# The first eight gate products of each block's merge made in the block's post stage and the next norm

## The chip, the cores and the metric

The program runs on the 8 cores of one Trainium2 chip. Each core takes one prompt of 2048 positions and 16 of the 128 sample sequences of 4 positions; the cores exchange nothing. The metric is the device time of the slowest core in microseconds (us), the median of the runs. One profiled execution stands beside it; its rows are of its slowest core, core 0.

A core has TensorE (PE: matmuls, with a queue of its own for weight loads), VectorE (DVE), ScalarE (ACT: activations, from tables that it loads), GpSimd (POOL) and SyncE (SP); the last two only issue DMAs here. Every engine runs its instructions in the order in which they stand and waits for others by semaphores.

## The reference

One layer of a decoder with two branches, HGRN2 and RWKV-7. What the change touches is the merge behind the branches:

```python
h = _rmsnorm(x, norm_mix_g)
u = jnp.einsum('btd,dc->btc', h, w_in)
u_a, u_b = u[..., :A_COLS], u[..., A_COLS:A_COLS + B_COLS]
u_g = u[..., A_COLS + B_COLS:]
o_a, s_a_new = _hgrn2_branch(u_a, lb, hgrn_norm_w, s_a)
o_b, s_b_new = _rwkv7_branch(u_b, u_b_prev, s_b, ...)
y_a = o_a.astype(x.dtype) @ w_a_out
y_b = o_b.astype(x.dtype) @ w_b_out
gate_a = jax.nn.sigmoid(u_g[..., :D_MODEL])
gate_b = jax.nn.sigmoid(u_g[..., D_MODEL:])
x = x + (gate_a * y_a + gate_b * y_b) @ w_out
h2 = _rmsnorm(x, norm_mlp_g)
x = x + jnp.square(jax.nn.relu(h2 @ w_up)) @ w_down
```

D_MODEL is 1024, each branch is 512 wide, the MLP 4096. A final norm follows. The gates u_g need h alone; y_a and y_b need the branches' outputs.

## The kernel before

A core cuts its prompt into 4 blocks (0 to 3) of 512 positions, 4 tiles each; the sample rows are a group of 64 (SAMPLE). For each group there is a *branch*: the norm, the projections (HGRN's f, q, g, then v), the transposes of k~ and the state steps of HGRN, the projections of RWKV with their mixing (h1), 4 tiles with their chain, and the post stage, which centres and normalises RWKV's output and writes it to `oT` (L999 on TensorE). And there is a *dense* part (`pe_dense`, L1128): the merge (L1155), the product with w_out (L1167, "o"), the norm of the MLP with its transposes (L1177), and twice up (L1189) and down (L1205), then the final norm, which VectorE makes in four operations (L1883).

`first_period` runs the branches of block 0 and the sample. Then come three periods: the branch of block b (1 to 3) beside the dense part of block b - 1. Both are generators. `run_period` (L223) gives the dense generator 0.59 of a step for each part of the branch (a part may count for up to 2). A branch has some 168 such parts, so that a period has 99 steps for the dense part, which has 95: 16 of the merge, 8 of o, 3 empty ones, 4 transposes, 64 of up and down (a down product is two steps). What is left is run at the period's end. The tail is the dense part of block 3 beside the sample's. Each engine runs the same generators, so one table of credits orders all of them; nothing else decides the order.

The merge works in 8 columns of 128 (`dj`). A column has two steps (s = 0 for HGRN, 1 for RWKV). Each is a gate product of 8 matmuls on hT, an output product of 4 on oT, a tanh by ScalarE (L1506, `mg_act.ta/.tb`) from the gate's bank into `ta` or `tb`, and an operation of VectorE (L1842, `m1`, `m2`) that multiplies it with the output's bank; after the second, L1845 adds both into `mT`. The banks are three (5, 6, 7), in turn, and a product waits for whoever reads the bank's content of three uses ago. Ahead of the merge TensorE waits for the last down product's add of the block before (`xr5`) and for `oTa` and `oTb` of its own block, that is for the end of the branch.

The weights of the dense part come in 26 pieces through a ring of 4 (`yring`), issued by SP in one queue (L589): a piece is asked for when the one four places earlier has been used. Piece dj holds the columns of the merge, those of the gates and those of the outputs. ScalarE issues the ring of the branch.

The post stage on TensorE: four times a product that centres (L1012), one of bonuses (L1013) and a sum of squares (L1015, "var"); then Ln and Exp by ScalarE (L1441, L1442); then four times rs (L1023) and g (L1024), and for each three operations of VectorE (L1769, L1770, L1772), of which the last writes oT. The norm of the next block begins on ScalarE when the last of these is done: four squares (L1228), Ln and Exp (L1231, L1232), VectorE's scaling (L1564), TensorE's transposes (L711), ScalarE's copies into hT (L1238).

Of the kernel before, what the change touches and what calls it, by code (L numbers as in the profile page):

```python
# [240 lines left out]
def build_nc(known):  # L241
# [18 lines left out]
    with contextlib.ExitStack() as st:  # L260
# [242 lines left out]
        def y_done(b, p):  # L503
# [707 lines left out]
        def pe(e):  # L1211
# [3 lines left out]
            for b in range(1, NBLK):  # L1215
                run_period(pe_branch(e, GR[b]), pe_dense(e, GR[b - 1]))
            for _ in together(pe_dense(e, GR[NBLK - 1]), pe_dense(e, GR[SAMPLE])):
                pass
# [275 lines left out]

        def act_dense(e, g):
            b, n, r = g.id, g.n, g.rows
            T, M = range(len(g.tiles)), YS if g.is_s else Y
            bank = itertools.cycle(M.banks)
# [3 lines left out]
            for dj in range(8):  # L1502
                for s, (t, name) in enumerate(((M.ta, "mg_act.ta"), (M.tb, "mg_act.tb"))):
                    if dj >= 2:
                        e.wait_ge(*on("mT", b, dj - 2))
                    e.activation(t[dj % 2][:, 0:n], pst[next(bank)][:, 0:n], AF.Tanh, bias=0.0, scale=0.5)._wait_ge(*on("mg_mm", b, 4 * dj + 2 * s)).then_inc(*inc(name, b, dj))  # L1506
                    next(bank)
# [38 lines left out]
        def act(e):  # L1546
# [26 lines left out]
        def dve_hgrn(e, g):  # L1573
# [61 lines left out]
            for i in T:  # L1635
# [195 lines left out]

        def dve_dense(e, g):
            b, n, r = g.id, g.n, g.rows
            T, M = range(len(g.tiles)), YS if g.is_s else Y
            bank = itertools.cycle(M.banks)
            _, r3, _, r5 = M.small
            for dj in range(8):
                ta, tb = M.ta[dj % 2][:, 0:n], M.tb[dj % 2][:, 0:n]
                for s, (t, act_step, dve_step) in enumerate(((ta, "mg_act.ta", "m1"), (tb, "mg_act.tb", "m2"))):
                    next(bank)  # L1840
                    e.wait_ge(*on(act_step, b, dj))
                    e.scalar_tensor_tensor(t, t, 1.0, pst[next(bank)][:, 0:n], ALU.add, ALU.mult)._wait_ge(*on("mg_mm", b, 4 * dj + 2 * s + 1)).then_inc(*inc(dve_step, b, dj))  # L1842
# [131 lines left out]
```

## Time and profile before

| | us |
|---|---|
| median of 3 runs | 1807.29 (1805.58 to 1886.67) |
| the profiled execution | 1804.87 |
| its span on the slowest core (core 0) | 1803.3 |
| spans of the other cores | 1790.6 to 1800.6 |
| TensorE busy | 1461.6 (81%) |
| VectorE busy | 843.9 (47%) |
| ScalarE busy | 725.9 (40%) |
| mean granted clock of TensorE, core 0 | 0.857 of 2.4 GHz |

The chain that ended last lies 64% on TensorE, 16% on VectorE and 9% on ScalarE, with 7% issue. In the execution shown the first period and its end take until about 415 us; then the periods of blocks 1, 2 and 3 start at about 415, 801.5 and 1183.6 us and the tail at 1562.6. In a timeline a row is a run of like instructions on one engine: its start, how long it was, its line and operation, its count, and in brackets how long the engine stood idle before it and what ended that. An x8 or x7 of 128x512 is one product of eight (some records of matmuls are missing). A row's length includes the last matmul's way through the array; the next run starts earlier than its end. A row of busy times by stretch gives the stretch and its length, then busy us (and instructions) of TensorE, its weight loads, VectorE, ScalarE and GpSimd, then the granted clock as a share of 2.4 GHz, the DMA share and GB/s. A matmul of 0.38 us in rows runs at 2.4 GHz, one of 0.6 at 1.2.

### The profile page before, as it was taken

How to read it: one execution, taken by the hardware profiler on the slowest of the kernel's cores; microseconds unless marked ns; L12 is line 12 of the kernel's file. 1: busy time of each engine (PE TensorE's matmuls, PEld its weight loads, DVE VectorE, ACT ScalarE, POOL GpSimd, SP SyncE). 2: the span in 40 equal slices, each digit the busy share in tenths (PEclk: the TensorE clock that was granted, in tenths of full speed). 3: DMA queues.
4: the chain of work that ended last, by engine and by line, in shares of the span. 5: the costliest groups of instructions: out<-in, count | busy, mean ns of one | idle time of the engine just before them, and what ended most of it. 6: DMA issues, size and time to landing. Idle time of an engine off the chain costs nothing.

```text
span 1803.3 us, 33348 instructions; the slowest of 8 cores (1790.6 to 1803.3 us)
## 1 busy us (share of the span) xinstructions
PE 1461.6 (81%) x13248; PEld 739.6 (41%) x13424; DVE 843.9 (47%) x1517; ACT 725.9 (40%) x1340; POOL 47.6 (3%) x92
## 2 busy tenths in 40 slices
PE   3667577788979788889889789879797888898994
PEld 2322466643433344424433345334343454344442
DVE  2456752534275734343457444352657344443232
ACT  3635555124366323343556234333664243324021
POOL 1000000000000000010000000000000000100000
PEclk9767555568989899989979899979898999898997
DMA  9965711145983457553413132344211131442231
GB/s 196 188 189 133 178 48 19 25 123 134 200 214 117 124 134 165 153 184 111 149 47 119 47 118 72 117 144 165 77 71 59 61 118 60 160 147 94 94 140 53
DMA packets 60837, 214.15 MB, mean 119 GB/s; under 512 B 20624, under 2 KB 29200, under 8 KB 44176
## 3 DMA queue, kind: packets, MB, share of 16 engines
q1 hardware_dynamic: 44384, 126.19, 20.6%
q0 software_dynamic: 12272, 58.56, 16.0%
q10 hardware_dynamic: 4032, 27.26, 4.4%
q8 instruction: 112, 1.84, 0.4%
q14 instruction: 37, 0.30, 0.1%
HBM read 198.13 MB, written 48.44 MB: 137 GB/s over the span
## 4 chain that ended last, share of the span: by engine, by line
PE 64%; DVE 16%; ACT 9%; issue 7%; DMA 2%; DVEq 0%; SPq 0%; ACTq 0%; POOL 0%; POOLq 0%
PE ps L1205 13%; PE ps L1189 11%; PE ps L1155 9%; PE ps L735 5%; PE ps L849 4%; PE ps L1167 3%; PE ps L946 2%; PE ps L1077 1%; PE ps L827 1%; PE ps L818 1%; PE ps L934 1%; PE ps L922 1%; DMA sb_xring<-wbfx 1%; PE ps L1023 1%; PE ps L1012 1%
## 5 line engine op out<-in xcount | busy, mean ns | idle before, releaser
L1189 PE MATMUL ps<-sb_hT,sb_yring 128*128 128x512 bf16 x972 | 253.2, 403 | 8.1 <-issue 5.9
L1205 PE MATMUL ps<-sb_yring,sb_ary 128*128 128x512 bf16 x964 | 229.9, 383 | 14.2 <-issue 7.7
L1868 DVE TENSOR_TENSOR sb_ary<-sb_ary 128x512 bf16<-128x512 f32 x128 | 87.9, 689 | 140.9 <-ACT sb_ary L1530 140.9
L1530 ACT ACTIVATE sb_ary<-ps 128x512 f32<-128x512 f32 x128 | 76.1, 597 | 186.6 <-PE ps L1189 186.3
L1189 PEld LDWEIGHTS ps<-sb_hT,sb_yring 128*128 128x128 bf16 x1024 | 95.9, 102 | 123.8 <-issue 37.4
L1205 PEld LDWEIGHTS ps<-sb_yring,sb_ary 128*128 128x128 bf16 x1024 | 93.7, 98 | 116.0 <-issue 17.1
L1155 PE MATMUL ps<-sb_hT,sb_yring 128*128 128x512 bf16 x499 | 127.3, 397 | 6.9 <-DVE sb_oT L1772 4.0
L1842 DVE SCALAR_TENSOR_TENSOR sb_ary<-sb_ary,ps 128x512 f32<-128x512 f32 x64 | 44.0, 688 | 186.8 <-PE ps L1155 184.9
L1879 DVE TENSOR_TENSOR sb_ary<-sb_ary,ps 128x512 f32<-128x512 f32 x64 | 44.0, 688 | 138.8 <-PE ps L1205 138.8
L1737 DVE TENSOR_TENSOR sb_arx<-ps,sb_arx 128x512 bf16<-128x512 f32 x80 | 55.1, 688 | 91.2 <-PE ps L946 90.8
L1407 ACT CAST sb_arx<-ps 128x512 bf16<-128x512 f32 x80 | 46.7, 584 | 123.7 <-PE ps L934 123.5
L735 PE MATMUL ps<-sb_hT,sb_xring 128*128 128x512 bf16 x340 | 84.5, 387 | 8.6 <-ACT sb_hT L1238 3.9
L849 PE MATMUL ps<-sb_hT,sb_xring 128*128 128x512 bf16 x321 | 80.7, 399 | 2.2 <-DVE sb_arx L1670 0.8
L1155 PEld LDWEIGHTS ps<-sb_hT,sb_yring 128*128 128x128 bf16 x512 | 50.3, 101 | 67.2 <-issue 16.6
L1155 PE MATMUL ps<-sb_oT,sb_yring 128*128 128x512 bf16 x253 | 67.6, 390 | 0.2
L1506 ACT ACTIVATE sb_ary<-ps 128x512 f32<-128x512 f32 x64 | 38.2, 597 | 71.7 <-PE ps L1155 71.6
L1167 PE MATMUL ps<-sb_yring,sb_ary 128*128 128x512 bf16 x249 | 61.6, 398 | 2.5 <-DVE sb_ary L1845 1.5
L946 PE MATMUL ps<-sb_arx 64*64 64x64 bf16 x1280 | 42.0, 206 | 18.0 <-ACT sb_arx L1407 17.2
L1724 DVE TENSOR_TENSOR sb_arx<-ps,sb_cst 128x512 bf16<-128x512 f32 x64 | 41.3, 686 | 29.8 <-PE ps L922 29.0
L735 PEld LDWEIGHTS ps<-sb_hT,sb_xring 128*128 128x128 bf16 x352 | 34.2, 99 | 48.8 <-issue 10.7
L849 PEld LDWEIGHTS ps<-sb_hT,sb_xring 128*128 128x128 bf16 x336 | 34.0, 103 | 45.8 <-issue 11.7
L946 PEld LDWEIGHTS ps<-sb_arx 64*64 64x64 bf16 x1280 | 32.6, 119 | 38.4 <-issue 37.9
(414 smaller groups left out, 2464.6 us busy)
## 6 DMA issues: line engine op xcount, KB each, us to landing
sb_yring<-wbf SPq DMA_DIRECT2D x54, 1024.0 KB, 4.9
sb_xring<-wbfx ACTq DMA_DIRECT2D x24, 1024.0 KB, 5.9
sb_yring<-wy POOLq DMA_DIRECT2D x18, 1024.0 KB, 11.8
wbf<-sb_yring SPq DMA_DIRECT2D x18, 1024.0 KB, 6.5
sb_yring<-wbf SPq DMA_DIRECT2D x24, 768.0 KB, 4.9
sb_ary<-xp POOLq DMA_DIRECT2D x16, 512.0 KB, 6.3
y_p<-sb_ary POOLq DMA_DIRECT2D x16, 512.0 KB, 3.6
sb_yring<-wy POOLq DMA_DIRECT2D x8, 768.0 KB, 9.6
```

The costliest lines, as they stand in the source:

```text
L735: m = e.matmul(pst[K.x[s % 2]][:, 0:n], w[:, k, j * 128:(j + 1) * 128], h[:, k, 0:n], start=k == 0, stop=k == 7)
L849: m = e.matmul(pst[K.x[i % 2]][:, 0:w], W[:, k, c:c + 128], h[:, k, 0:w], start=k == 0, stop=k == 7)
L946: m = e.matmul(Q[rs, o], Ln[rs, par, 0, q, :], R[rs, par * 4 + q, :], start=True, stop=True)
L1155: m = e.matmul(p, w(at, k), rhs, start=k == 0, stop=k == ng - 1)
L1167: m = e.matmul(p, M.mT[:, k, i * 128:i * 128 + r], wo[:, k, :], start=k == 0, stop=k == 7)
L1189: m = e.matmul(p, wu[:, k, (fb % 4) * 128:(fb % 4 + 1) * 128], h[:, k, 0:n], start=k == 0, stop=k == 7)
L1205: m = e.matmul(p, M.aT[:, k, i * 128:i * 128 + r], wd[k // 8][:, k % 8, :], start=k == 0, stop=k == 15)
L1407: e.copy(slot(LM, 0), p8(Q))._wait_ge(*on("inv.qa", b, i, lev)).then_inc(*inc("inv_act.Ln", b, i, lev))
L1530: e.activation(M.rl[s % 2][:, 0:n], pst[next(bank)][:, 0:n], AF.Relu)._wait_ge(*on("up_mm", b, s)).then_inc(*inc("rl", b, s))
L1737: e.tensor_tensor(Rn[R0].rearrange("p h c -> p (h c)"), P[lev % 2][R0, :], R[R0].rearrange("p h c -> p (h c)"), ALU.add)._wait_ge(*on("inv ...
L1842: e.scalar_tensor_tensor(t, t, 1.0, pst[next(bank)][:, 0:n], ALU.add, ALU.mult)._wait_ge(*on("mg_mm", b, 4 * dj + 2 * s + 1)).then_inc(*in ...
L1868: e.tensor_tensor(M.aT[:, s % 16, 0:n], rl, rl, ALU.mult)._wait_ge(*on("rl", b, s)).then_inc(*inc("aT", b, s))
```

## The change

Blocks 1 to 3 make the gates of their first four columns, eight products, apart from the outputs: `pe_gates` is a third generator, whose steps are chained behind the dense part of the block before. What the period's credit doesn't reach is carried to the front of the next period (`early`), or, after block 3, made in one run ahead of the tail. `act_gates` does the same for the tanh; `dve_gates` has eight empty steps, to keep the engines' credits alike. The tanh results need a place until the outputs come: columns 0 and 1 have ta and tb, column 2 the upper half of mT, column 3 the buffers `rl` of the up stage. The gates wait for `xr5` of the block before and for their piece of the ring, not for oT. In the merge the first eight steps are then output products alone. Block 0 and the sample keep their order.

```diff
-def run_period(branch, dense):
-    credit = 0.0
+def run_period(branch, dense, gates):
+    credit, parts = 0.0, itertools.chain(dense, gates)
     for room in branch:
         credit += (room or 1.0) * DENSE_PER_PART
         while credit >= 1.0:
-            next(dense, None)
+            next(parts, None)
             credit -= 1.0
     for _ in dense:
         pass

+def later_periods(branch, gates, dense, g):
+    early = iter(())
+    for b in range(1, NBLK):
+        parts = itertools.chain(early, dense(g[b - 1]))
+        early = gates(g[b])
+        run_period(branch(g[b]), parts, early)
+    for _ in early:
+        pass
+    for _ in together(dense(g[NBLK - 1]), dense(g[SAMPLE])):
+        pass
...
+        gates_ahead = lambda g: 4 if 0 < g.id < NBLK else 0
+        late = Y.mT[:, 4:8, :].rearrange("p k c -> p (k c)").bitcast(F32)
+        Y.gate = [(Y.ta[0], Y.tb[0]), (Y.ta[1], Y.tb[1]), (late[:, 0:512], late[:, 512:1024]), (Y.rl[0], Y.rl[1])]
+        def gate_at(g, dj, s):
+            M = YS if g.is_s else Y
+            return Y.gate[dj][s] if dj < gates_ahead(g) else (M.ta, M.tb)[s][dj % 2][:, 0:g.n]
+        def bank_use(g, dj, s, gate):
+            G = gates_ahead(g)
+            if dj < G:
+                return 2 * dj + s if gate else 2 * G + 2 * dj + s
+            return 4 * dj + 2 * s + (0 if gate else 1)
...
+        def pe_gate(e, g, dj, s):
...
+            W, at = y_piece(b, dj), 1024 * s
+            if k0 >= 3:
+                e.wait_ge(*on(*before[k0 - 3]))
+            for k in range(8):
+                m = e.matmul(pst[bank_at(g, k0)][:, 0:n], W[:, at + k * 128:at + k * 128 + 128], hT_of(g)[:, k, 0:n], start=k == 0, stop=k == 7)
+            m.then_inc(*inc("gt_mm", b, 2 * dj + s))
+
+        def pe_gates(e, g):
+            for dj in range(gates_ahead(g)):
+                for s in range(2):
+                    if dj == 0 and s == 0:
+                        e.wait_ge(*on("xr5", g.id - 1, 1, 1, len(GR[g.id - 1].tiles) - 1))
+                    if s == 0:
+                        e.wait_ge(*y_in(g.id, dj))
+                    pe_gate(e, g, dj, s)
+                    yield
...
             for dj in range(8):
                 e.wait_ge(*y_in(b, dj))
                 W = y_piece(b, dj)
-                w = lambda at, k: W[:, at + k * 128:at + k * 128 + 128]
-                for s, (ng, at, src, freed) in enumerate(((8, 0, h, ("mg_act.ta", b, dj)), (4, 2048, 0, ("m1", b, dj)), (8, 1024, h, ("mg_act.tb", b, dj)), (4, 2560, 4, ("m2", b, dj)))):
...
+                for s in range(2):
+                    if dj >= gates_ahead(g):
+                        pe_gate(e, g, dj, s)
+                    k0, at = bank_use(g, dj, s, False), 2048 + 512 * s
+                    if k0 >= 3:
+                        e.wait_ge(*on(*used[k0 - 3]))
+                    for k in range(4):
+                        m = e.matmul(pst[bank_at(g, k0)][:, 0:n], W[:, at + k * 128:at + k * 128 + 128], O[:, 4 * s + k, 0:n], start=k == 0, stop=k == 3)
+                    m.then_inc(*inc("mg_mm", b, 2 * dj + s))
+                    yield
...
+        def act_gates(e, g):
+            for dj in range(gates_ahead(g)):
+                for s in range(2):
+                    act_gate(e, g, dj, s)
+                    yield
...
+        def dve_gates(e, g):
+            for _ in range(2 * gates_ahead(g)):
+                yield
```

What follows shows it in the order of the instructions, lines as numbered in either kernel. The first place is TensorE's queue from the last bonus product of the post stage of block 1. Before:

```order
L1013 MATMUL ps<-sb_arx,sb_cst 128x512
L1015 MATMUL ps<-sb_arx,sb_cstf 8x512
L1023 MATMUL ps<-sb_arx,sb_cstf 128x512
L1024 MATMUL ps<-sb_arx,sb_wgu 128x512
L1023 MATMUL ps<-sb_arx,sb_cstf 128x512
L1024 MATMUL ps<-sb_arx,sb_wgu 128x512
L1023 MATMUL ps<-sb_arx,sb_cstf 128x512
L1024 MATMUL ps<-sb_arx,sb_wgu 128x512
L1023 MATMUL ps<-sb_arx,sb_cstf 128x512
L1024 MATMUL ps<-sb_arx,sb_wgu 128x512
L1155 MATMUL ps<-sb_hT,sb_yring 128x512 x8
L1155 MATMUL ps<-sb_oT,sb_yring 128x512 x4
```

and in the changed kernel from the last var (L1046; one gate product, L1163, stands in front of it):

```order
L1046 MATMUL ps<-sb_arx,sb_cstf 8x512
L1163 MATMUL ps<-sb_hT,sb_yring 128x512 x8
L1054 MATMUL ps<-sb_arx,sb_cstf 128x512
L1055 MATMUL ps<-sb_arx,sb_wgu 128x512
L1054 MATMUL ps<-sb_arx,sb_cstf 128x512
L1055 MATMUL ps<-sb_arx,sb_wgu 128x512
L1163 MATMUL ps<-sb_hT,sb_yring 128x512 x8
L1054 MATMUL ps<-sb_arx,sb_cstf 128x512
L1055 MATMUL ps<-sb_arx,sb_wgu 128x512
L1054 MATMUL ps<-sb_arx,sb_cstf 128x512
L1055 MATMUL ps<-sb_arx,sb_wgu 128x512
L1163 MATMUL ps<-sb_hT,sb_yring 128x512 x32
```

L1015 is now L1046, L1023 and L1024 are L1054 and L1055, and L1155 is L1163 for gates and L1206 for outputs. Three gate products stand inside the post and four more right behind it; the eighth is between the transposes of the norm.

The second place is the same queue in the post stage of block 2, from the first rs product. Before, it read as the first fence does. In the changed kernel:

```order
L1054 MATMUL ps<-sb_arx,sb_cstf 128x512
L1055 MATMUL ps<-sb_arx,sb_wgu 128x512
L1054 MATMUL ps<-sb_arx,sb_cstf 128x512
L1055 MATMUL ps<-sb_arx,sb_wgu 128x512
L1255 MATMUL ps<-sb_yring,sb_ary 128x512 x8
L1054 MATMUL ps<-sb_arx,sb_cstf 128x512
L1055 MATMUL ps<-sb_arx,sb_wgu 128x512
L1054 MATMUL ps<-sb_arx,sb_cstf 128x512
L1055 MATMUL ps<-sb_arx,sb_wgu 128x512
L1255 MATMUL ps<-sb_yring,sb_ary 128x512 x8
L1163 MATMUL ps<-sb_hT,sb_yring 128x512 x24
L742 MATMUL ps<-sb_cst,sb_arx 128x128 x8
```

L1255 is the down product (L1205 before), of which two half products more (L1255 x8 each) stand around the last var. The down products of block 1 that stood ahead of the post stage are now inside it, and the gates of block 2 behind it. In post 3 it is the same, with four more half products and all eight gates after it.

The third place is ScalarE's queue where the v products of block 2 begin (CAST is the copy of v; then Ln and a scaling for the decay; the pair at the end is Exp). Before:

```order
L1255 DMA sb_xring<-wbfx 128x2048
L1506 ACTIVATE sb_ary<-ps 128x512
L1279 CAST sb_arx<-ps 128x512
L1285 ACTIVATE sb_arx<-sb_arx,sb_pv 128x512
L1288 ACTIVATE sb_arx<-sb_arx,sb_pv 128x512
L1279 CAST sb_arx<-ps 128x512
L1285 ACTIVATE sb_arx<-sb_arx,sb_pv 128x512
L1288 ACTIVATE sb_arx<-sb_arx,sb_pv 128x512
L1293 ACTIVATE sb_arx<-sb_arx 128x512
L1294 ACTIVATE sb_arx<-sb_arx 128x512
```

and changed:

```order
L1302 DMA sb_xring<-wbfx 128x2048
L1543 ACTIVATE sb_ary<-ps 128x512
L1326 CAST sb_arx<-ps 128x512
L1332 ACTIVATE sb_arx<-sb_arx,sb_pv 128x512
L1335 ACTIVATE sb_arx<-sb_arx,sb_pv 128x512
L1543 ACTIVATE sb_ary<-ps 128x512
L1326 CAST sb_arx<-ps 128x512
L1332 ACTIVATE sb_arx<-sb_arx,sb_pv 128x512
L1335 ACTIVATE sb_arx<-sb_arx,sb_pv 128x512
L1340 ACTIVATE sb_arx<-sb_arx 128x512
L1341 ACTIVATE sb_arx<-sb_arx 128x512
```

L1506 is now L1543, the tanh of a gate; L1279, L1285, L1288, L1293 and L1294 are L1326, L1332, L1335, L1340 and L1341. One tanh now stands behind the first Ln, and three more follow in front of, between and behind the next pairs of Exp. In block 3 it is the same. The queues of SP and GpSimd have the same DMAs in the same order.

## Rows read from the trace of the kernel before

**Rows 1.** Busy us per engine in two periods; PEclk is TensorE's granted clock.

```profile
801.50:1183.60 382.10, 328.09 (x2918) 155.83 (x2966) 185.90 (x311) 165.31 (x291) 6.35 (x12) 0.91 0.30 105
1183.60:1562.60 379.00, 324.34 (x2921) 154.47 (x2969) 186.95 (x312) 164.93 (x290) 3.45 (x6) 0.92 0.26 93
```

**Rows 2.** TensorE's and SP's timeline, post of block 1: start, length, [idle before <-releaser].

```profile
782.38 45.51 SPq L589 DMA_DIRECT2D sb_yring<-wbf  x5
...
784.89 1.02 PE L1015 MATMUL ps<-sb_arx,sb_cstf 128*8 128x512 f32 x2 [0.47 <-ACT sb_arx L1436]
...
788.57 1.87 PE L1023 MATMUL ps<-sb_arx,sb_cstf 8*128 8x512 f32 x2 [2.65 <-ACT sb_arx L1442]
...
801.50 3.57 PE L1155 MATMUL ps<-sb_hT,sb_yring 128*128 128x512 bf16 x8 [2.01 <-DVE sb_oT L1772]
...
806.20 1.89 PE L1155 MATMUL ps<-sb_hT,sb_yring 128*128 128x512 bf16 x8
807.93 1.03 PE L1155 MATMUL ps<-sb_oT,sb_yring 128*128 128x512 bf16 x4
```

**Rows 3.** VectorE's timeline, post of block 1 and the norm behind it.

```profile
787.19 4.87 DVE L1883 SCALAR_TENSOR_TENSOR sb_ary<-sb_ary,sb_small,sb_pbc 128x1024 f32<-128x1024 f32 x4 [2.03 <-ACT sb_small L1544]
...
791.98 0.68 DVE L1769 TENSOR_TENSOR sb_arx<-sb_arx,ps 128x512 f32<-128x512 f32 x1
...
800.50 0.75 DVE L1772 SCALAR_TENSOR_TENSOR sb_oT<-sb_arx,sb_pv,ps 128x512 bf16<-128x512 f32 x1
...
816.59 2.47 DVE L1564 SCALAR_TENSOR_TENSOR sb_arx<-sb_arx,sb_small,sb_pbc 128x1024 bf16<-128x1024 f32 x2
```

**Rows 4.** ScalarE's timeline, the same stretch.

```profile
787.58 0.63 ACT L1442 ACTIVATE sb_arx<-sb_arx 8x512 f32<-8x512 f32 x1
...
801.34 1.06 ACT L1228 ACTIVATE sb_arx<-sb_arx 128x1024 bf16<-128x1024 f32 x1 [13.13 <-DVE sb_oT L1772]
...
803.55 1.28 ACT L1506 ACT_TABLE_LOAD   x1
...
810.28 0.20 ACT L1232 ACTIVATE sb_small<-sb_small 128x4 f32<-128x4 f32 x1
```

**Rows 5.** Busy us and granted clock: post of block 1, the norm, state stage of block 2.

```profile
787.00:802.00 15.00, 10.10 (x13) 2.48 (x15) 13.44 (x16) 1.83 (x4) 4.25 (x8) 0.56 0.58 216
...
802.00:824.00 22.00, 17.77 (x95) 8.42 (x96) 9.70 (x11) 14.90 (x22) 0.00 (x0) 0.91 0.36 135
...
890.00:932.00 42.00, 32.27 (x186) 14.99 (x187) 23.75 (x33) 20.34 (x36) 0.00 (x0) 0.72 0.10 36
```

**Rows 6.** TensorE's timeline: first projections of blocks 2 and 3.

```profile
822.96 1.89 PE L735 MATMUL ps<-sb_hT,sb_xring 128*128 128x512 bf16 x7 [1.30 <-ACT sb_hT L1238]
...
1207.77 2.81 PE L735 MATMUL ps<-sb_hT,sb_xring 128*128 128x512 bf16 x7 [3.92 <-DMA sh_p<-sb_arx]
```

**Rows 7.** TensorE's timeline: behind the v products, and a wait in the state stage.

```profile
889.53 0.61 PE L752 MATMUL ps<-sb_cst,sb_arx 128*128 128x128 bf16 x8 [3.06 <-DVE sb_arx L1590]
...
908.12 0.32 PE L790 MATMUL ps<-sb_arx,sb_Shb 128*128 128x64 bf16 x4 [1.56 <-ACT sb_Shb L1312]
```

**Rows 8.** ScalarE's timeline beside the v products of block 2; first row a tanh.

```profile
867.19 0.60 ACT L1506 ACTIVATE sb_ary<-ps 128x512 f32<-128x512 f32 x1 [1.13 <-PE ps L1155]
...
874.09 0.59 ACT L1279 CAST sb_arx<-ps 128x512 bf16<-128x512 f32 x1 [1.99 <-PE ps L744]
874.70 1.28 ACT L1285 ACT_TABLE_LOAD   x1
875.99 0.81 ACT L1285 ACTIVATE sb_arx<-sb_arx,sb_pv 128x512 f32<-128x512 f32 x1
...
879.77 0.62 ACT L1293 ACTIVATE sb_arx<-sb_arx 128x512 f32<-128x512 f32 x1
```

**Rows 9.** TensorE's timeline, start of the tail.

```profile
1561.80 1.03 PE L1112 MATMUL ps<-sb_cstf,sb_Hr 128*64 128x128 f32 x4 [1.90 <-DVE sb_oT L1772]
1562.63 3.62 PE L1155 MATMUL ps<-sb_hT,sb_yring 128*128 128x512 bf16 x8
```

More of the change, by code:

```diff
@@ L1123, in build_nc @@
         tile_steps = lambda g: (None, None, None, 0) if g.is_s else range(4)
+        def pe_gate(e, g, dj, s):
+            b, n, k0 = g.id, g.n, bank_use(g, dj, s, True)
+            before = {bank_use(g, d, t, gate): (("mg_act.ta", "mg_act.tb")[t] if gate else ("m1", "m2")[t], b, d) for d in range(8) for t in range(2) for gate in (True, False)}
+            W, at = y_piece(b, dj), 1024 * s
[13 more added lines that the diff above has]
+                    yield
         def pe_dense(e, g):
@@ L1214, in pe @@
             first_period(*(functools.partial(f, e) for f in (pe_norm, pe_hgrn, pe_h1, pe_rwkv)), GR[0], GR[SAMPLE])
[L1215 to L1218, printed above, removed]
+            later_periods(*(functools.partial(f, e) for f in (pe_branch, pe_gates, pe_dense)), GR)
         def act_norm(e, g):
@@ L1497, in act_dense @@
             T, M = range(len(g.tiles)), YS if g.is_s else Y
-            bank = itertools.cycle(M.banks)
+            bank = itertools.islice(itertools.cycle(M.banks), 32, None)
             if b == 0:
@@ L1502, in act_dense @@
             for dj in range(8):
[L1503 to L1507, printed above, removed]
+                for s in range(2):
+                    if dj >= gates_ahead(g):
+                        if dj >= 2:
+                            e.wait_ge(*on("mT", b, dj - 2))
+                        act_gate(e, g, dj, s)
                     yield
@@ L1834, in dve_dense @@
             T, M = range(len(g.tiles)), YS if g.is_s else Y
-            bank = itertools.cycle(M.banks)
+            bank = itertools.islice(itertools.cycle(M.banks), 32, None)
             _, r3, _, r5 = M.small
             for dj in range(8):
[L1838 to L1842, printed above, removed]
+                for s in range(2):
+                    t = gate_at(g, dj, s)
+                    e.wait_ge(*on(("mg_act.ta", "mg_act.tb")[s], b, dj))
+                    e.scalar_tensor_tensor(t, t, 1.0, pst[bank_at(g, bank_use(g, dj, s, False))][:, 0:n], ALU.add, ALU.mult)._wait_ge(*on("mg_mm", b, 2 * dj + s)).then_inc(*inc(("m1", "m2")[s], b, dj))
                     if s:
                         e.wait_ge(*on("m1", b, dj))
-                        e.tensor_tensor(M.mT[:, dj, 0:n], ta, tb, ALU.add)._wait_ge(*on("m2", b, dj)).then_inc(*inc("mT", b, dj))
+                        e.tensor_tensor(M.mT[:, dj, 0:n], gate_at(g, dj, 0), t, ALU.add)._wait_ge(*on("m2", b, dj)).then_inc(*inc("mT", b, dj))
                     yield
```

30 lines of the change are left out of this document (9 added, 21 removed).

## The prediction

> **What bounds the kernel now.** I read the busy times of four stretches first [rows 1]. TensorE is busy 328.1 of 382.1 us in the second period and 324.3 of 379.0 in the third, VectorE under half: the kernel is bound by TensorE wherever there is work in its queue, and loses time where the order written in the code makes it wait. So what a reordering can give is idle time of TensorE and time at the lower of its clocks, and it must be looked for place by place.
>
> The timeline of TensorE in the post stage of block 1 [rows 2] shows one such place. Between the last sum of squares (784.89) and the first merge product (801.50) it waits 2.65 us for the exponential of ScalarE and 2.01 us for the last oT. VectorE sets the pace there [rows 3]: it spends 4.87 us on the final norm of the block before (L1883), starts L1769 only at 791.98 and ends the last oT at 801.25. ScalarE has nothing between 788.2 and 801.3 [rows 4]. The granted clock is 0.56 in these 15 us against 0.91 in the next 22 [rows 5]: TensorE falls to its lower level (1.2 GHz) at its 2.65 us wait, and the first merge product of eight takes 3.57 us where one at 2.4 GHz takes 1.89 [rows 2]. Posts 2 and 3 read alike, 382.1 and 760.4 us later.
>
> In the norm behind it TensorE waits for transposes and copies, the last time 1.30 us [rows 6], and ScalarE sets the pace: four squares, broken by a tanh of the merge that has to wait for its slow product and for a table load of 1.28 us, until 810.48 [rows 4]. From there VectorE and TensorE take 12.5 us until the first projection at 822.96.
>
> **The change part by part.** A product of eight (a gate, a projection, half of a down product) costs 1.73 us (806.20 to 807.93 [rows 2]), an output product of four half of that, 0.87. None is added or removed; 8 gates of each of blocks 1 to 3 move. They go at the end of the dense parts, and the credit of 0.59 per branch part is unchanged: a period has room for 99 parts where the dense of a block has 95. So only post 1 receives gates (three inside it and five around the norm). From then on everything dense runs 4 parts later in period 2 and 8 later in period 3: posts 2 and 3 are filled with four half down products each, and block 3 hands 4 half products and all 8 gates to the tail. Copies and adds move with them. SP's and POOL's queues keep their order; of the ring's pieces, 0 and 1 are fetched before post 1, and 2 and 3 are issued at 782.38 [rows 2], while the first gate that reads piece 2 stands behind all four rs products.
>
> *Post 1.* The gate in front of the last sum of squares costs 1.73 less the 0.47 wait there, +1.3. Behind it ScalarE has tanh, then Ln: it must load the table for tanh, and again for Ln, 2 x 1.28 + 0.6 = 3.2 us later than now. But VectorE is on its 4.87 us until 791.98 anyway, which covers all but about 1 us. At 2.4 GHz oT is 0.6 us later. At 1.2 GHz the gate between the second and third rs product takes 3.45 us and holds rs: 4.4 us. I take +2.
>
> *Norm 2.* No table load and no slow product stand between the squares any more; VectorE has its four scalings (2 x 1.24 in one row [rows 3]) in one run. ScalarE: 1.5 (product and tanh of the fourth gate) + 4.2 (squares) + 1.2 (two tanh) + 1.7 (load, Ln, Exp) = 8.6 us; scalings, transposes and the last copy 4.9 + 0.6 + 1.0 + waits = 7.2, and 0.7 to the projection: 16.5 for 21.7 us. **-5**, with 9.5 us of dense work in it for 13.0.
>
> *Projections and v products of block 2.* Before, 11 merge parts (2.6 us) and 4 o parts (1.73) beside 16 products: 35.5 + 27.7 us and 3.1 of idle [rows 7]. Now 7 outputs and 8 merge parts: 26.9 + 27.7. But four of the merge parts now stand beside the Ln and Exp of the decay, in one queue of ScalarE. The trace has one table load there (874.70, 1.28 us, and the next activation at 875.99 [rows 8]); with tanh, Ln, tanh, Ln, tanh it becomes six. Walked through row by row (copy 0.59, Ln and scaling 0.81 each, Exp 0.62, tanh 0.60), ScalarE ends at 21.9 us from the first v product and the k~ transposes start at 22.9, for 15.6 us now; TensorE has 15.6 of work in it. So 7.3 us idle for 3.4: saved 8.6, lost 3.9, **-4.5**. The switches are hidden by nothing: ScalarE was already full there.
>
> The Trainium skill prices such a switch higher: "ScalarE: Activation LUTs", section "What ACT_TABLE_LOAD costs", adds a drain of 1380 ns to the load of 1283 ns. The row agrees on the load, and shows no drain, the next instruction starting 10 ns behind it. By this rule of the Trainium skill the ten extra loads of the two v stages would cost another 14 us and the sum would end at 1805; I give that 0.02, taken out of the chance of the lockstep below, which ends on the same side.
>
> *State stage and h1 of block 2.* Four o parts move into waits of TensorE on VectorE and ScalarE (1.56 us is one [rows 7]; TensorE is busy 32.3 of these 42 us), and the clock of 0.72 there, some 23 us at the lower level [rows 5], should rise: -4. The norm of the MLP moves from there into h1, where transposes stand in place of up products: +1. **-3**.
>
> *Post 2.* The final norm of VectorE (4.87) now comes behind the post, so L1769 starts when rs is there, 2 us earlier, and four half products (6.9 us) stand in the gaps. At 2.4 GHz that makes -2; at 1.2 GHz the one in front of the third rs makes it +3. Between them, nearer to -2, as the gap at which the clock fell is now filled: **-0.5**. (The 6.9 us are work that block 2's state stage took over; this balances.)
>
> *Norm 3.* The squares wait for the last down product and its add, and VectorE runs the final norm beside them; hidden. TensorE's first projection waits for sh_p (3.92 us [rows 6]), 5 us behind the fourth scaling as now: **-2.5**.
>
> *Period 3.* Projections and v: 3 gates, 8 outputs, 4 merge parts, 22.5 for 35.5, less 4.1 of idle: **-9**. Behind it +17.3 (4 merge and 4 more o parts) - 13.8 (8 half products out of the tile stage) - 4 (state) + 3 (h1 has fewer products to put into VectorE's time) - 0.5 (post 3) = **+2**.
>
> *Tail.* It starts with 4 half products (6.9), waits 0.7 for their add, and keeps the clock up where it was low until 1567 (-2.2); the outputs of blocks 3 and the sample then want 3 x 0.68 us of VectorE a pair and the sample's three small ones besides, slightly more than TensorE takes, +0.5. **+6**; its first products now are slow ones [rows 9].
>
> Sum: 2 - 5 - 4.5 - 3 - 0.5 - 2.5 - 9 + 2 + 6 = -14.5. The profiled execution took 1804.9 us (span 1803.3), so 1790.4; the median of the runs is 2.4 higher, and I say 1791.
>
> **The rivals.** *The clock falls in all three posts as now* (chance 0.18). For it: in rows 5 it stayed low although TensorE counts as busy 10 of 15 us. Against: its fall came with the 2.65 us wait, which is filled. Then post 1 is 2.4 us longer, posts 2 and 3 3.5 each, and the tail keeps its 2.2: -14.5 + 11.6, **1802**.
>
> *ScalarE and the banks go in lockstep in the v stages* (0.12), slower than before. Each tanh waits for a gate, the gate for a bank that VectorE frees, VectorE for the tanh before, all in order behind the block's own work. If each of the four merge parts takes 1.28 + 0.6 + 2.7 (four of VectorE's operations of 0.68 in front) + 1.73 + 0.87 = 7 us and more, instead of the 4 to 5 that I walked through, the stage reaches 32 us. It decides from about 7 us a part: twice +9 on 1791, **1809**.
>
> *The fillers do more than I let them* (0.15): posts 2 and 3 at 2.4 GHz, -3, the stretch around the state stage of blocks 2 and 3 at 2.4 GHz, of whose 23 slow us a quarter is TensorE's own pace, another -6, and the v stage's idle no longer than now, -4: **1778**.
>
> *The change only shifts idle time* (inside the forecast's 0.55, at its upper end): the credit is unchanged, and what post and norm gain the v stage and the tail give back.
>
> **How the numbers follow.** Forecast 0.55 (1784 to 1798), clock 0.18, more 0.15, lockstep 0.12. The likeliest is 1791. The range reaches to 1777 and 1807, which leaves out most of the lockstep case and the far end of the good one. Over 2% is about what a measurement of this kernel can tell from no change, 36 us: faster by that needs every case of the good rival and more, 0.04; slower 0.02.
>
> **What would show it.** In the profile after: the wait of 2.65 us at L1442 gone; table loads at Ln of the decay three per block for one; between post and first projection 16 to 17 us for 21.7; the k~ transposes idle 7 us in blocks 2 and 3; clock in post 2 over 0.8; the tail (first output product to end) not shorter. It is wrong if the v stage is longer than 30 us, or if oT of post 2 ends later, counted from its first centred product, than the 30.4 us of now.

## The result and the profile after

The changed kernel takes 1798.46 us (median of 10 runs, 1790.77 to 1802.86), the kernel before 1809.57 us beside it. The ratio is 0.9938, 95% interval 0.9921 to 0.9954: about 11 us faster, within 2%. The profiled execution took 1800.87 us, on core 7 (span 1799.3); TensorE is busy 1469.7 us of it. The rows of after are of core 7, whose post 1 starts 1.57 us later than that of core 0 in the rows before.

What follows goes by stages. Each number of the table is worked out from the records of one execution: the time from the first record of a stage's line to that of the next stage's, as the mean of the eight cores (in parentheses the standard deviation of the cores, where it is over 1; for "until post 1" it is up to 5.5 and not printed). The stages start at: projection L735 (766 after), v product L744 (775), k~ transpose L752 (783), first up-projection of RWKV's mixing L849 (880), its last, post L1012 (1043), end of the last oT L1772 (1825). "Shift" and the last two columns are experiments told below.

| stage | before | after | shift only | late tanh | room 1.678 |
|---|---|---|---|---|---|
| until post 1 | 768.4 | 765.9 | 766.5 | 765.8 | 767.7 |
| post 1 | 30.4 | 34.8 | 30.4 | 29.9 | 29.9 |
| norm 2 | 22.4 | 16.9 (1.1) | 15.5 | 14.6 | 18.2 |
| projections 2 | 49.2 | 37.1 | 49.2 | 37.1 | 44.0 |
| v 2 | 17.3 | 24.8 | 24.8 | 24.8 | 17.3 |
| state 2 | 38.5 (1.5) | 35.7 (1.3) | 35.6 | 35.9 | 41.6 |
| h1 2 | 50.3 | 46.9 | 46.9 | 46.7 | 50.5 |
| tiles 2 | 170.6 | 170.3 | 169.6 (1.4) | 168.6 (1.3) | 170.0 |
| post 2 | 30.4 | 28.0 | 29.1 | 29.3 | 29.9 |
| norm 3 | 24.7 | 22.8 | 22.6 (1.3) | 22.0 | 21.2 |
| projections 3 | 50.3 | 33.2 | 43.5 | 33.8 (1.1) | 46.3 |
| v 3 | 17.3 | 24.8 | 24.8 | 24.8 | 17.3 |
| state 3 | 38.4 | 47.8 (1.6) | 47.4 (2.6) | 47.7 (1.6) | 39.2 (1.1) |
| h1 3 | 50.1 | 49.9 | 49.7 | 49.8 | 50.6 |
| tiles 3 | 167.8 (1.3) | 167.5 (2.1) | 168.0 (2.1) | 167.6 (1.1) | 170.2 |
| post 3 | 30.4 | 28.6 | 29.2 (1.2) | 29.6 (1.2) | 29.9 |
| tail | 241.1 | 250.9 (1.4) | 248.5 | 251.2 (2.4) | 233.3 (1.3) |
| sum | 1797.5 | 1786.2 | 1801.1 | 1779.2 | 1777.0 |

"Norm 2" is the norm of block 2, "h1 2" the projections of its RWKV, "tiles 2" its four tiles, "post 2" its post stage. Until post 1 both kernels run the same code, and the 2.5 us between them are what executions differ by; from post 1 on the change brings -8.8 us. It gives in norms and projections and takes in post 1, the v stages, the state stage of block 3 and the tail.

Post 1, timeline of TensorE on core 7; it answers to [rows 2]:

```profile
785.84 1.89 PE L1163 MATMUL ps<-sb_hT,sb_yring 128*128 128x512 bf16 x8
787.66 1.02 PE L1046 MATMUL ps<-sb_arx,sb_cstf 128*8 128x512 f32 x2
788.61 1.90 PE L1163 MATMUL ps<-sb_hT,sb_yring 128*128 128x512 bf16 x8
793.48 1.15 PE L1054 MATMUL ps<-sb_arx,sb_cstf 8*128 8x512 f32 x2 [2.96 <-ACT sb_arx L1489]
794.56 0.61 PE L1055 MATMUL ps<-sb_arx,sb_wgu 128*128 128x512 bf16 x1
795.09 2.07 PE L1054 MATMUL ps<-sb_arx,sb_cstf 8*128 8x512 f32 x2
```

The wait for the exponential is not gone, it is 2.96 us for 2.65, and behind it rs runs at the lower clock (2.07 us). ScalarE shows why, [rows 4] of after:

```profile
786.91 1.28 ACT L1599 ACT_TABLE_LOAD   x1
788.21 0.20 ACT L1599 ACTIVATE sb_small<-sb_small 128x4 f32<-128x4 f32 x1
788.44 0.20 ACT L1600 ACTIVATE sb_small<-sb_small 128x4 f32<-128x4 f32 x1
788.67 1.28 ACT L1543 ACT_TABLE_LOAD   x1
789.96 0.60 ACT L1543 ACTIVATE sb_ary<-ps 128x512 f32<-128x512 f32 x1
790.58 1.28 ACT L1488 ACT_TABLE_LOAD   x1
791.87 0.59 ACT L1488 ACTIVATE sb_arx<-ps 8x512 f32<-8x512 f32 x1
792.49 0.63 ACT L1489 ACTIVATE sb_arx<-sb_arx 8x512 f32<-8x512 f32 x1
```

VectorE covers most of that, as [rows 3] let one expect, but not the slow gate between rs products:

```profile
788.76 4.87 DVE L1939 SCALAR_TENSOR_TENSOR sb_ary<-sb_ary,sb_small,sb_pbc 128x1024 f32<-128x1024 f32 x4 [2.03 <-ACT sb_small L1600]
794.66 0.69 DVE L1822 TENSOR_TENSOR sb_arx<-sb_arx,ps 128x512 f32<-128x512 f32 x1 [1.03 <-PE ps L1054]
...
802.27 0.69 DVE L1822 TENSOR_TENSOR sb_arx<-sb_arx,ps 128x512 f32<-128x512 f32 x1 [2.81 <-PE ps L1054]
```

L1822 starts 22.2 us into the post for 21.1 before (+1.1), and then waits 2.81 us: together the +3.9 of this core (+4.4 as the mean of the cores).

In posts 2 and 3, half down products stand in the same places and ScalarE has no tanh. Busy times of four stretches (post 1, norm 2, post 2 and post 3 of after), to hold against the 0.56 of [rows 5]:

```profile
772.50:806.70 34.20, 30.77 (x95) 9.96 (x94) 17.67 (x22) 15.92 (x26) 4.24 (x8) 0.90 0.58 220
806.70:822.80 16.10, 10.30 (x65) 5.25 (x63) 5.56 (x5) 13.22 (x20) 0.00 (x0) 0.89 0.01 1
1137.70:1165.70 28.00, 27.53 (x89) 8.92 (x87) 13.35 (x19) 10.13 (x17) 0.00 (x0) 0.95 0.34 127
1517.20:1547.70 30.50, 30.03 (x86) 9.38 (x85) 13.48 (x19) 7.94 (x13) 0.00 (x0) 0.85 0.14 52
```

TensorE is busy 27.5 of 28.0 us in post 2, at 0.95. The v stage of block 2, TensorE (it answers to [rows 7]), then ScalarE ([rows 8]):

```profile
876.48 1.87 PE L1206 MATMUL ps<-sb_oT,sb_yring 128*128 128x512 bf16 x4 [2.61 <-ACT sb_ary L1543]
878.14 2.68 PE L1163 MATMUL ps<-sb_hT,sb_yring 128*128 128x512 bf16 x8
882.74 1.02 PE L1206 MATMUL ps<-sb_oT,sb_yring 128*128 128x512 bf16 x4 [1.92 <-ACT sb_ary L1543]
884.74 0.61 PE L783 MATMUL ps<-sb_cst,sb_arx 128*128 128x128 bf16 x8 [0.97 <-DVE sb_arx L1643]
```

```profile
862.42 1.28 ACT L1332 ACT_TABLE_LOAD   x1
863.72 0.81 ACT L1332 ACTIVATE sb_arx<-sb_arx,sb_pv 128x512 f32<-128x512 f32 x1
864.44 0.80 ACT L1335 ACTIVATE sb_arx<-sb_arx,sb_pv 128x512 f32<-128x512 f32 x1
865.26 1.28 ACT L1543 ACT_TABLE_LOAD   x1
866.55 0.60 ACT L1543 ACTIVATE sb_ary<-ps 128x512 f32<-128x512 f32 x1
867.05 0.58 ACT L1326 CAST sb_arx<-ps 128x512 bf16<-128x512 f32 x1
867.64 1.28 ACT L1332 ACT_TABLE_LOAD   x1
```

Three loads in one part of the merge and its neighbours; there are six in the stage for one, 51 in the whole program for 37. TensorE waits mostly for a bank that a tanh has to free (2.61 and 1.92 us), and 0.97 us at the k~ transposes.

The tail has a wait that the kernel before does not have, here on core 7:

```profile
1584.74 1.89 PE L1163 MATMUL ps<-sb_hT,sb_yring 128*128 128x512 bf16 x8 [3.62 <-DMA sb_yring<-wbf]
```

It is the fifth column's first gate, and it waits for its weights (2.0 to 3.6 us on the eight cores). With their gates made ahead, the first four columns of the merge have output products alone and take 2.4 us each for 5.9 before; a place in the ring comes free with a column's last output product, so the fifth piece was asked for only at 1573.91.

### The profile page after: what moved, and what is told of

It reads as the page before. It is cut to its first block, busy times and chain, and to the rows that moved or that the text cites. A ratio compares the mean times of both kernels' runs of the same rounds, so it can differ in the third digit from the quotient of the medians.

```text
span 1799.3 us, 33538 instructions; the slowest of 8 cores (1776.9 to 1799.3 us)
## 1 busy us (share of the span) xinstructions
PE 1469.7 (82%) x13424; PEld 734.7 (41%) x13424; DVE 843.8 (47%) x1517; ACT 742.4 (41%) x1354; POOL 47.5 (3%) x92
## 4 chain that ended last, share of the span: by engine, by line
PE 63%; DVE 14%; ACT 12%; issue 7%; DMA 3%; DVEq 0%; SPq 0%; ACTq 0%; POOL 0%; POOLq 0%
PE ps L1255 14%; PE ps L1239 11%; PE ps L766 5%; PE ps L1163 4%; PE ps L880 3%; PE ps L1217 3%; PE ps L1206 2%; PE ps L977 1%; PE ps L1108 1%; PE ps L1054 1%; PE ps L953 1%; PE ps L858 1%; PE ps L849 1%; PE ps L1043 1%; PE ps L965 1%
## 5 line engine op out<-in xcount | busy, mean ns | idle before, releaser
L1239 PE MATMUL ps<-sb_hT,sb_yring 128*128 128x512 bf16 x1024 | 257.8, 398 | 2.9 <-DVE sb_arx L1790 1.8
L1255 PE MATMUL ps<-sb_yring,sb_ary 128*128 128x512 bf16 x1024 | 247.3, 391 | 4.7 <-DVE sb_arx L1790 4.6
L1255 PEld LDWEIGHTS ps<-sb_yring,sb_ary 128*128 128x128 bf16 x1024 | 95.7, 100 | 121.3 <-issue 23.9
L1163 PE MATMUL ps<-sb_hT,sb_yring 128*128 128x512 bf16 x512 | 128.6, 401 | 7.8 <-DMA sb_yring<-wbf 3.6
L1454 ACT CAST sb_arx<-ps 128x512 bf16<-128x512 f32 x80 | 46.7, 583 | 95.3 <-PE ps L965 94.9
L1163 PEld LDWEIGHTS ps<-sb_hT,sb_yring 128*128 128x128 bf16 x512 | 51.1, 102 | 72.9 <-issue 23.1
L1206 PE MATMUL ps<-sb_oT,sb_yring 128*128 128x512 bf16 x256 | 68.0, 389 | 9.0 <-ACT sb_ary L1543 9.0
L1217 PE MATMUL ps<-sb_yring,sb_ary 128*128 128x512 bf16 x256 | 62.3, 393 | 3.4 <-DVE sb_ary L1901 3.4
L1543 ACT ACTIVATE sb_ary<-ps 128x512 f32<-128x512 f32 x64 | 38.1, 596 | 65.1 <-PE ps L1163 65.0
L977 PE MATMUL ps<-sb_arx 64*64 64x64 bf16 x1280 | 41.7, 206 | 16.7 <-ACT sb_arx L1454 16.6
L766 PEld LDWEIGHTS ps<-sb_hT,sb_xring 128*128 128x128 bf16 x352 | 34.3, 100 | 49.6 <-issue 12.1
L953 PE MATMUL ps<-sb_arx 64*64 64x64 bf16 x1280 | 29.7, 210 | 23.4 <-DVE sb_arx L1777 10.7
```

The costliest lines, as they stand in the source:

```text
L766: m = e.matmul(pst[K.x[s % 2]][:, 0:n], w[:, k, j * 128:(j + 1) * 128], h[:, k, 0:n], start=k == 0, stop=k == 7)
L953: m = e.matmul(P[ci * 64:ci * 64 + 64, oc:oc + 64], x[hs, q, cs], y[hs, q, cs], start=True, stop=True)
L977: m = e.matmul(Q[rs, o], Ln[rs, par, 0, q, :], R[rs, par * 4 + q, :], start=True, stop=True)
L1163: m = e.matmul(pst[bank_at(g, k0)][:, 0:n], W[:, at + k * 128:at + k * 128 + 128], hT_of(g)[:, k, 0:n], start=k == 0, stop=k == 7)
L1206: m = e.matmul(pst[bank_at(g, k0)][:, 0:n], W[:, at + k * 128:at + k * 128 + 128], O[:, 4 * s + k, 0:n], start=k == 0, stop=k == 3)
L1217: m = e.matmul(p, M.mT[:, k, i * 128:i * 128 + r], wo[:, k, :], start=k == 0, stop=k == 7)
```

## The experiments

My theory from the traces was that the change gains by moving 8 gates (13.8 us a period) out of the projections, where they cost their full time, into post and norm, where TensorE waits; and that it loses by table loads in post 1 and in the v stages, and by handing parts on. The rival was that the gain is the shift of the dense work itself, which fills posts 2 and 3.

**All gates in their own post.** `e1_credit`:

```diff
-DENSE_PER_PART = 0.59
+DENSE_PER_PART = 0.62
```

> The changed kernel with a credit of 0.62 per branch part for 0.59: a period now has room for 104 parts, so all eight gates of a block stand in its own post stage (two in the last tile, five before the variance is done, one behind it) and nothing of the dense work is handed to the next period. Read by stages, as means over the cores: the v stage should have its one table load and 17.3 us again (24.8 in the changed kernel), and the tail should be about 10 us shorter than the changed kernel's. Theory (the v stages and the carried-over parts give back most of what posts and norms gain): 1788 to 1794, below the changed kernel's 1798. Rival (the gain of the change is the filling of posts 2 and 3 with half down products, which are not there now behind the variance): posts at 33 us or more with the clock low, and 1797 to 1806.

Measured: 1.0032 (0.9997 to 1.0067) of before, 1809.44 us: no gain, and above both forecasts. The v stages are at 17.0 as expected and the tail at 232.2, 18.7 below the changed kernel's where I expected about 10, but other stages lost as much. The posts are at 32.1 to 32.6 us, short of the rival's 33, so this run decides between neither. The same edit on the kernel before says what:

> The kernel before with the credit of 0.62 alone and no gate moved. It holds what the credit does by itself: the half down products leave the post stage (5.2 us of work), the norm gets one merge part more. Theory: 1805 to 1812, as post loses its filler. Rival (a denser dense stream is what gains): 1795 to 1800, and then the gain of the first run here is not the gates'.

Measured: 1.0057 (1.0038 to 1.0075). Without a gate moved, the credit costs: until post 1 773.8 us for 768.4, state stages +2.6 and +3.8, tiles 3 +5.6; the three posts, at 25.6 to 26.0, give back 13.9 us and the two norms (+4.8 and +4.2) take 9 of them. So `e1_credit` held two edits. Against `e3_before_credit` the gates ahead are worth 11 us in the sums of stages (1798.0 for 1809.2), but these are of one execution each; the ratios are 1.0032 and 1.0057 and their intervals overlap, so this pair alone does not show it. I had taken the credit for free; its 0.6%, 10 us, is the larger part of the 15 us and more by which the theory's forecast was missed, and the rest is open.

**Two columns.** `e2_two_columns`:

```diff
-        gates_ahead = lambda g: 4 if 0 < g.id < NBLK else 0
+        gates_ahead = lambda g: 2 if 0 < g.id < NBLK else 0
```

> The changed kernel with two columns (four gates) ahead instead of four, credit 0.59. 95 dense parts and 4 gates are the 99 parts of a period: nothing is carried over, and each period is like period 1 of the changed kernel. Theory: each post +4 as measured there (34.8 for 30.4 us), each norm -5, the v stages at 17.3 and the tail as before: 1803 to 1807, the gates' gain in the norm paid for in the post. Rival (gates ahead gain by themselves, whatever is carried): 1795 or less.

Measured: 1.0033 (1.0013 to 1.0052), slower by 6 us and above the 1803 to 1807 that I expected; the rival is out. Posts are at 34.2, 34.9 and 34.8 us, as post 1 of the changed kernel, the tail is 7.0 shorter, but the norms gain only 1.3 and 1.0 us for the 5 that I said. In norm 2 there now stand five output products and one or two gates, and 10.8 of its 21.1 us are at 1.2 GHz, for 3.3 of 16.9 in the changed kernel. That the order of these products makes the norm long was not tested.

**The shift alone.** `e4_shift_only` is the kernel before with empty parts (in each engine's program; PE's shown):

```diff
+            early = iter(())
             for b in range(1, NBLK):
-                run_period(pe_branch(e, GR[b]), pe_dense(e, GR[b - 1]))
+                parts = itertools.chain(early, pe_dense(e, GR[b - 1]))
+                early = iter([None] * 8)
+                run_period(pe_branch(e, GR[b]), parts, early)
```

> The kernel before, no gate moved, but with eight empty parts behind each dense part, of which four are carried into period 2 and eight into period 3, so that all later dense work stands as many parts later as in the changed kernel. This is the shift alone. Theory: v stages of blocks 2 and 3 at 24 to 26 us for 17.3 (merge parts with tanh beside the decay's Ln), posts 2 and 3 at about 28 us for 30.4 with more half down products in them, tail +7 to +10 us, the norms of blocks 2 and 3 longer or equal as they hold empty parts and then slow ones: 1809 to 1818, slower than before. Rival (the gain of the change is the shift, which fills posts 2 and 3): 1797 to 1803.

Measured: 1.0031 (1.0014 to 1.0048), slower, the rival's 1797 to 1803 is out. The column of the table reads like the changed kernel in v, state, h1, tiles and nearly in the tail. It differs in post 1 (30.4 for 34.8) and in projections 2 and 3 (49.2 and 43.5 for 37.1 and 33.2). In projections 2 that is 7 gates at 1.73, in projections 3 it is 5 gates (8.7) and 1.6 us more: products that the change makes in post and norm. There they cost +4.4 us in post 1, +1.4 in norm 2 and +0.2 in norm 3 (the norms of this run are shorter than before the change, not longer as I had expected). So the gain is theirs, and the shift by itself costs about 4 us by the sums (1801.1 for 1797.5), 6 by the ratio.

**The tanh behind the Ln.** `e5_late_tanh`:

```diff
         def act_gates(e, g):
-            for dj in range(gates_ahead(g)):
-                for s in range(2):
-                    act_gate(e, g, dj, s)
-                    yield
+            late = [(dj, s) for dj in range(gates_ahead(g)) for s in range(2)]
+            for k in range(len(late)):
+                if k:
+                    act_gate(e, g, *late[k - 1])
+                if k == len(late) - 1:
+                    act_gate(e, g, *late[k])
+                yield
```

> The changed kernel with ScalarE's tanh of the early gates one part later in its order, so that in post 1 the Ln and Exp of the variance stand in front of the first tanh; the table of the final norm's Ln is then still loaded. Theory (the 2.96 us wait for rs in post 1 is two table loads and a tanh in front of the Ln): rs of post 1 begins 3 us earlier, post 1 is 31 to 32 us for 34.8, nothing else moves, 1795 (0.998 of the changed kernel). Rival (VectorE, with the final norm until 21 us into the post, sets the pace anyway, or the low clock does): post 1 stays over 33.5 and the time at 1798.

Measured: 0.9902 (0.9883 to 0.9922), which is 0.9964 of the changed kernel for the 0.998 expected. Post 1 is 29.9 us for 34.8, 4.9 shorter where I expected 3 and shorter than before the change, and norm 2 is 2.3 shorter. ScalarE and TensorE there, core 7 (L1602 is the final norm's Ln, L1488 the variance's):

```profile
779.76 1.28 ACT L1602 ACT_TABLE_LOAD   x1
781.06 0.20 ACT L1602 ACTIVATE sb_small<-sb_small 128x4 f32<-128x4 f32 x1
781.29 0.21 ACT L1603 ACTIVATE sb_small<-sb_small 128x4 f32<-128x4 f32 x1
781.57 0.59 ACT L1488 ACTIVATE sb_arx<-ps 8x512 f32<-8x512 f32 x1
782.19 0.63 ACT L1489 ACTIVATE sb_arx<-sb_arx 8x512 f32<-8x512 f32 x1
782.84 1.28 ACT L1543 ACT_TABLE_LOAD   x1
```

```profile
781.47 1.90 PE L1163 MATMUL ps<-sb_hT,sb_yring 128*128 128x512 bf16 x8
783.30 1.12 PE L1054 MATMUL ps<-sb_arx,sb_cstf 8*128 8x512 f32 x2
784.35 0.39 PE L1055 MATMUL ps<-sb_arx,sb_wgu 128*128 128x512 bf16 x1
784.67 1.12 PE L1054 MATMUL ps<-sb_arx,sb_cstf 8*128 8x512 f32 x2
785.72 0.39 PE L1055 MATMUL ps<-sb_arx,sb_wgu 128*128 128x512 bf16 x1
785.95 1.89 PE L1163 MATMUL ps<-sb_hT,sb_yring 128*128 128x512 bf16 x8
```

One load serves both Ln, the wait of 2.96 us is gone, and with it the low clock: the gate between the rs products takes 1.89 us for 3.62. Of the stage 4.2 us are left at 1.2 GHz, for 10.7 (and 11.9 before; means of the cores' clock records).

**Two columns with the late tanh.** The edit of the run above on `e2_two_columns`.

> Two columns ahead instead of four, with the tanh one part later as in the run beside it. With the tanh in its place, two columns gave posts of 34.2 to 34.9 us for 30.4 and 1.0033 of the kernel before. Theory: each of the three posts 3 us shorter than that, 1804. Rival (the gates themselves, at the low clock, hold rs): posts within 1 us of 34.5, 1813.

Measured: 0.9971 (0.9950 to 0.9993), posts at 29.9, 30.0 and 29.9 us: 4.3 to 4.9 us shorter, where I expected 3, and the ratio is 0.6% lower. What the run before showed in one post holds in all three.

**Without the loads.** `e8_no_tanh` leaves the tanh of the gates out (Identity in its place), so its output is not the layer's; it serves to measure the loads:

> The changed kernel with the tanh of all merge gates left out (ScalarE copies the bank through Identity, scale 0.5, an operation of the same size): it needs no table of its own, so that no load stands beside the decay's Ln. Theory (the v stages are long by their table loads): v stages of blocks 2 and 3 at 18 to 19.5 us for 24.8, with one table load for six, post 1 at 32 for 34.8. Rival (it is the lockstep of tanh, bank and VectorE, whatever the loads): v stages at 23 or more.

Measured: v stages of 18.6 us for 24.8, with one load each, and 1779.17 us in its one run. The 6.2 us are close to five loads of 1.28 (6.4). TensorE at the end of the stage, core 1:

```profile
862.80 1.03 PE L1206 MATMUL ps<-sb_oT,sb_yring 128*128 128x512 bf16 x4
863.66 1.89 PE L1163 MATMUL ps<-sb_hT,sb_yring 128*128 128x512 bf16 x8
865.39 1.03 PE L1206 MATMUL ps<-sb_oT,sb_yring 128*128 128x512 bf16 x4
867.60 0.61 PE L783 MATMUL ps<-sb_cst,sb_arx 128*128 128x128 bf16 x8 [1.18 <-DVE sb_arx L1643]
```

No wait for a bank is left, on any core: merge parts beside the decay cost little but for the loads (18.6 us for the 17.3 of before), and there is no lockstep of its own. Post 1 is at 29.9 for the 32 expected, as with the late tanh: there too it was the loads.

**Room in the norms.** `e7_norm_room` has the late tanh and in all three `_norm` generators

```diff
-                yield
+                yield 1.7 if 1 < g.id < NBLK else None
```

> The changed kernel with the late tanh and, in the norms of blocks 2 and 3, 1.7 instead of 1 of room per part: four more dense parts find room there, so that no period hands dense work on, the v stages have their products with w_out instead of merge parts, and all credits elsewhere are as before. Theory (the change's loss is what stands in the v stages and is carried into the tail): v stages 17.3 for 24.8, projections longer by 6 to 8 and norms by 2 to 4, posts 2 and 3 at 31 to 32 with gates in them, tail 234 for 251: 1788 to 1793. Rival (posts 2 and 3 full of half products were the change's gain): posts at 34 and 1800 to 1806.

Measured: 0.9876 (0.9859 to 0.9893), 1784.4 us, below both forecasts. v 17.8 and tail 233.6 are as the theory had them, and the projections are 6.1 and 11.6 us longer than in the changed kernel; but posts 2 and 3 are at 33.9 and 34.9 us. TensorE waited there once more, in post 2 of core 0, now for VectorE, whose L1819, its last operation on the bonuses, for which rs waits, starts at 1159.36 behind the four operations of the final norm (from 1154.57, 4.87 us):

```profile
1160.19 1.09 PE L1054 MATMUL ps<-sb_arx,sb_cstf 8*128 8x512 f32 x2 [2.12 <-DVE sb_arx L1819]
...
1162.96 3.43 PE L1163 MATMUL ps<-sb_hT,sb_yring 128*128 128x512 bf16 x8
```

**The same with an even number.** `e9_room_even` has 1.678 for 1.7:

> The late tanh with room 1.678 instead of 1.7 in the norms of blocks 2 and 3. With 1.7 the credit ran 0.13 of a part ahead, which put VectorE's last half sum and final norm at another place in posts 2 and 3 (33.9 and 34.9 us) than in post 1 (29.9 us); 1.678 makes exactly four parts more, so that the order in all three posts is that of post 1. Theory (it was this order, VectorE's 4.87 us final norm in front of what rs waits for): posts 2 and 3 at 30 us, the rest as with 1.7: 1775 to 1780. Rival (posts 2 and 3 are long because of what stands in the norms, or by the clock): posts at 33 or more and 1784 again.

Measured: 0.9851 (0.9821 to 0.9882), 1781.53 us, about 25 us below before and just above the 1775 to 1780 expected. Posts 2 and 3 are at 29.9 us on every core, and in post 2 of core 0 the last L1819 (1153.93) now stands ahead of the final norm (1156.65): it was the order. Yet the sum of stages is 1777.0 for 1777.1: of the 9 us, state 2 (41.6 for 37.1), tiles (170.0 and 170.2 for 166.3 and 166.9) and projections took as much. Why tiles and state moved with the shift of a fraction of a part was not tried further. Both of these versions are faster than the changed kernel; between them the intervals overlap.

## Why the prediction was right and where it was not

Forecast 1791 in 1777 to 1807, within 2%; measured 1798.5. The sum of the forecast was -14.5; the change brought -8.8 by stages and 11 us by the medians. (The sum itself gives 1790.4 for the profiled execution; with the 2.4 us that it names for the median it should have said 1792.8, not 1791.) Point by point, by the terms of the sum:

- **Bound and place of the gain**: held. TensorE bounds, and `e4_shift_only` shows the gates themselves to be the gain.
- **Post 1, +2**: +4.4. The working was right for either clock and I took a value between; it was the +4.4 that I had for 1.2 GHz. The late table loads cost VectorE the 1.1 us that I had left uncovered; the rest is the slow gate in front of the third rs. What failed here is taking the clock to rise because the gap is filled: the new loads put a gap of 2.96 us in the place of the old one.
- **Norm 2, -5**: -5.5 (16.9 us; 16.5 forecast).
- **Projections and v of block 2, -4.5**: -12.1 + 7.5 = -4.6. The stage was 7.5 longer where I had walked through 7.3. The idle time stands mostly at the output products (2.61 and 1.92 us), not at the k~ transposes, a place that I had wrong with the right amount. On the loads the Trainium skill, "ScalarE: Activation LUTs", section "What ACT_TABLE_LOAD costs", has a drain of 1380 ns beside each; by an estimate from its figures the five further loads of a stage would be worth 13.3 us. The run without them gives 6.2, and the load in the rows is followed by the next activation after 10 ns. The trace disagrees with the drain here.
- **State and h1 of block 2, -3**: -2.7 - 3.5 = -6.2. The time at 1.2 GHz in the state stage fell from 16.8 to 6.4 us, and h1, which I had longer by 1, became shorter by 3.5: it has 10.4 us of dense products for 17.3.
- **Post 2, -0.5**: -2.3, the full value at 2.4 GHz. TensorE is busy without a gap there. That is the rival "the fillers do more", true in part.
- **Norm 3, -2.5**: -1.9. **Projections and v of period 3, -9**: -17.0 + 7.5 = -9.5.
- **Rest of period 3, +2**: +9.4 - 0.2 - 0.3 - 1.7 = +7.2. This is the term that was furthest off. Its count of work was right: by the dense matmuls of 128x512 in the trace (times 0.216 us) the state stage got 15.6 us more (104 for 32), h1 12.1 less (24 for 80), the tile stage the same (eight half products leave at its end and as many products enter at its start), which is the +17.3 - 13.8 of the sum; post 3 took four of the half products into its gaps. But I took the 13.8 off as time. The work left h1, not the tile stage, and h1 became only 0.2 us shorter by it: its "+3" should have been +11.9. TensorE, which waited 1.0 us in h1 of block 3 before, waits 9.7 there now, longest for VectorE's scaling in the norm of the MLP (L1915), which stands between VectorE's own operations of h1. The state stage hid 6.2 us of its new work, for the 4 forecast.

```profile
1333.61 1.01 PE L1227 MATMUL ps<-sb_cst,sb_ary 128*128 128x128 bf16 x8 [4.02 <-DVE sb_ary L1915]
```

- **Tail, +6**: +9.9. The four half products came (7.07 us in one row, and a wait of 0.98), and the clock was kept up: the first gates take 0.22 us a matmul (4.91 for 22), where the first eight took 3.62 before. But the 2.2 us for it were taken back by the wait of 3.62 us for the fifth column's weights, a step that the prediction does not have: it followed the ring for the gates, not for a merge without them. From the first gate to the first product with w_out it is 52.5 us on core 7 for 50.8 on core 0 before.

```profile
1549.38 7.07 PE L1255 MATMUL ps<-sb_yring,sb_ary 128*128 128x512 bf16 x32
1557.43 4.91 PE L1163 MATMUL ps<-sb_hT,sb_yring 128*128 128x512 bf16 x22 [0.98 <-DVE sb_ary L1935]
```

That 1791 is within 8 us of the result is in part luck: h1 of block 3 (8.9 too low), the tail (3.9) and post 1 (2.4) went one way, state and h1 of block 2 (3.2), the state stage of block 3 (2.2) and posts 2 and 3 (3.0) the other.

The rivals: the clock fell as before in post 1 alone; the lockstep did not come, and `e8_no_tanh` shows that what is lost in the v stage is loads. What I gave as signs came as said for the norm (16.1 us on core 7), the loads, the clock of post 2 (0.95) and the tail. Two did not come: the wait at the exponential in post 1 did not go, and the k~ transposes did not wait 7 us. For the first I had put down the two loads and the tanh, 3.2 us, and hidden them behind VectorE, which was right for VectorE; but what a wait does to the clock is not hidden by another engine.

## What to carry to other kernels

A product that depends on nothing late is worth moving to where TensorE waits, but the helper it needs on another engine moves with it: look what table that engine has loaded at the new place, and put the helper behind the functions of the other table, not among them. When parts are handed to the next period, count the work that leaves and enters each stage, and take it off as time only where TensorE still sets the pace without it: h1 of block 3 lost 12.1 us of products and became 0.2 us shorter. A loop that gives products away also needs its weights sooner than before (here 2.4 us a column for 5.9), so look whether the ring still keeps up. And an edit of a rate is no neutral way to undo a shift: it moves every stage, so run it on the old kernel too.

## What was not expected of the hardware

One order of two activations was worth 7 us of 1799: 3.2 us of loads and tanh in front of the Ln became a 2.96 us wait of TensorE, and with it 10.7 us at 1.2 GHz for 4.2. The time at 1.2 GHz by itself tells little of the whole, though: from the first projection of block 1 on it is 214 us before, 178 in the changed kernel, 192 with room 1.678, which is faster than the changed kernel by some 9 us (sums of stages). The same code until post 1 differed by 2.5 us between two executions, and on single cores by more than that; below that, only stages tell kernels apart, not their sums.
